# Layer 1's attention: the third and fourth score product one turned chunk forward, the last turned chunk behind the fourth exponential

## The diff under test

The token string of layer 1 is reordered. S2 with E1, and S3 with E2, stand ahead of a chunk that they stood behind, and one C moves from the front part to behind E3 and D3. All six chunks are still turned, in the same order, and the arithmetic is the same. Since every engine follows the list, ScalarE's high part of the last chunk comes behind the fourth exponential, VectorE's low part of it ahead of the next group's first maximum, and the copies of the output come behind the third score in place of ahead of it.

```diff
 INTERLEAVE = ("S0 S1 F E0 D0 C S2 E1 C F D1 C E2 S3 D2 C C E3 D3 F C F".split(),
-              "S0 S1 F F E0 D0 C C E1 S2 C D1 C E2 S3 D2 C C E3 D3 F".split())
+              "S0 S1 F F E0 D0 C E1 S2 C D1 C E2 S3 D2 C C E3 D3 C F".split())
```

## The computation

```python
def attend(q, k, v, mask=None, sink=None):
    s = jnp.einsum('bqhgd,bkhd->bhgqk', q, k).astype(jnp.float32) * (HEAD_DIM ** -0.5)
...
    m = jnp.max(s, axis=-1, keepdims=True)
...
    e = jnp.exp(s - m)
    den = jnp.sum(e, axis=-1, keepdims=True)
...
    p = (e / den).astype(v.dtype)
    return jnp.einsum('bhgqk,bkhd->bqhgd', p, v)

def global_latent_attention(q, k_all, v_all):
    B, T = q.shape[:2]
    nb = T // BLK
    def block(n):
        qb = lax.dynamic_slice_in_dim(q, n * BLK, BLK, axis=1)
        return attend(qb, k_all, v_all)
    out = lax.map(block, jnp.arange(nb))
    return jnp.moveaxis(out, 0, 1).reshape(B, T, -1)
```

## The kernel as it stood

| what | value |
|---|---|
| time, median of 3 runs | 1521.07 us (1517.98 to 1523.14) |
| the profiled execution | 1517.07 us, span 1515.3 us |
| TensorE busy | 1436.7 us, 95% of the span |
| VectorE busy | 1032.7 us, 68% |
| ScalarE busy | 716.1 us, 47% |
| GpSimd busy | 563.4 us, 37% |
| mean granted TensorE clock | 0.987 |

### Its profile

The page is one execution under the profiler, slowest core; times in us unless marked ns, Lnnn a source line. Parts: engine busy times, 40 slices in busy tenths (PEclk is TensorE's granted clock), DMA queues, the critical chain, the costliest instruction groups (busy, mean ns, idle before and its releaser), DMA issues.

```text
span 1515.3 us, 21720 instructions
## 1 busy us (share of the span) xinstructions
PE 1436.7 (95%) x7514; PEld 1176.3 (78%) x7514; DVE 1032.7 (68%) x1645; ACT 716.1 (47%) x1245; POOL 563.4 (37%) x509
## 2 busy tenths in 40 slices
PE   3999999999999999999999699899999999999998
PEld 1887567778888888887788588778778888888886
DVE  2468877567678667757879778888876444445445
ACT  3332676444332333224455645687865544444222
POOL 2231545343232232321134422475533444444443
PEclk9999999999999999999999899999999999999999
DMA  8230740232464346333997222010012333333331
GB/s 355 56 105 30 271 175 28 85 98 85 132 186 152 96 142 194 111 112 119 250 258 170 78 75 71 27 44 1 1 34 65 96 99 97 97 97 111 97 96 70
DMA packets 138257, 169.16 MB, mean 112 GB/s; under 512 B 8308, under 2 KB 96632, under 8 KB 137152
## 3 DMA queue, kind: packets, MB, share of 16 engines
q1 hardware_dynamic: 132928, 159.44, 32.7%
q0 software_dynamic: 4608, 8.39, 3.2%
q10 hardware_dynamic: 640, 0.26, 0.1%
HBM read 165.94 MB, written 2.14 MB: 111 GB/s over the span
## 4 chain that ended last, share of the span: by engine, by line
PE 81%; DVE 8%; ACT 4%; DMA 3%; issue 2%; POOL 1%; SPq 0%; POOLq 0%; DVEq 0%; ACTq 0%
PE ps L572 22%; PE ps L573 22%; PE ps L574 22%; PE ps L1740 4%; PE ps L1544 3%; PE ps L1753 2%; DMA start_w<-in_ada_w_dram 2%; PE ps L1755 2%; DMA fast_more<-in_ffn_w_down_dram 1%; PE ps L1649 1%; ACT prob L1577 1%; PE ps L1066 1%; PE ps L935 1%; ACT pT_hi L1795 0%; DVE fg_lo L2643 0%
## 5 line engine op out<-in xcount | busy, mean ns | idle before, releaser
L564 POOL TENSOR_TENSOR w_lo<-raw,w_hi 128x1024 fp32r<-128x1024 f32 (+1 forms) x116 | 275.9, 2380 | 473.9 <-ACT w_hi L558 473.9
L572 PE MATMUL ps<-hT_hi,w_hi 128*128 128x512 f32 (+1 forms) x1096 | 388.0, 354 | 4.4 <-DVE hT_lo L2166 3.7
L573 PE MATMUL ps<-hT_lo,w_hi 128*128 128x512 f32 (+1 forms) x1096 | 385.6, 352 | 0.0
L574 PE MATMUL ps<-hT_hi,w_lo 128*128 128x512 f32 (+1 forms) x1096 | 383.4, 350 | 0.0
L572 PEld LDWEIGHTS ps<-hT_hi,w_hi 128*128 128x128 f32 x1096 | 207.6, 189 | 41.2 <-DVE hT_lo L2166 5.6
L574 PEld LDWEIGHTS ps<-hT_hi,w_lo 128*128 128x128 f32 x1096 | 207.0, 189 | 28.7
L573 PEld LDWEIGHTS ps<-hT_lo,w_hi 128*128 128x128 f32 x1096 | 207.6, 189 | 26.7
L558 ACT ACTIVATE w_hi<-raw 128x1024 fp32r<-128x1024 f32 (+1 forms) x137 | 142.3, 1041 | 97.0 <-PE ps L574 78.0
L1606 POOL TENSOR_SCALAR prob<-prob,small 128x768 f32<-128x768 f32 (+3 forms) x108 | 85.9, 796 | 116.2 <-DVE small L1597 116.2
L2469 DVE SCALAR_TENSOR_TENSOR conv_b<-ps,convw,conv_b 128x511 f32<-128x511 f32 (+1 forms) x63 | 39.7, 658 | 114.4 <-ACT conv_b L2412 114.4
L572 PE MATMUL ps<-w_hi,hT_hi 128*128 128x512 f32 (+1 forms) x288 | 111.4, 387 | 5.3 <-DVE hT_lo L907 2.9
(11 more groups left out here) (306 smaller groups left out, 2842.3 us busy)
## 6 DMA issues: line engine op xcount, KB each, us to landing
raw<-in_ffn_w_up_dram SPq DMA_DIRECT2D x84, 512.0 KB, 3.8
ada_w_up<-in_ada_w_dram SPq DMA_DIRECT2D x48, 512.0 KB, 4.1
ada_w<-in_ada_w_dram SPq DMA_DIRECT2D x32, 512.0 KB, 4.6
raw<-in_ffn_w_down_dram SPq DMA_DIRECT2D x56, 256.0 KB, 4.5
raw<-in_ffn_w_down_dram SPq DMA_DIRECT2D x21, 512.0 KB, 3.5
fast_more<-in_ffn_w_down_dram SPq DMA_DIRECT2D x38, 256.0 KB, 3.9
start_w<-in_ada_w_dram SPq DMA_DIRECT2D x8, 1024.0 KB, 8.5
raw<-in_ffn_w_down_dram POOLq DMA_DIRECT2D x24, 256.0 KB, 6.0
```

What stands on the lines that cost most here:

```text
L564: by.tensor_tensor(split_to(w_lo, phase, m, width), split_from(phase, m, width), split_to(w_hi, phase, m, width).bitcast(F32), ALU.subtrac ...
L572: nc.tensor.matmul(outp, s_hi, m_hi, start=first, stop=False, skip_group_check=True)
L573: nc.tensor.matmul(outp, s_hi, m_lo, start=False, stop=False, skip_group_check=True)
L574: return nc.tensor.matmul(outp, s_lo, m_hi, start=False, stop=last, skip_group_check=True)
```

## Measured

Change in run time: +0.69%.

The changed kernel took 1530.84 us (median of 6 runs, 1527.45 to 1532.72), against 1520.27 us for the kernel before (6 runs on the same chip): a ratio of 1.0069, 95% interval 1.0056 to 1.0081, so 10.6 us slower. The profiled execution took 1531.97 us, its span 1530.2 us.

A forecast was written before the change was run, and what follows sets the result against it. Layer 1's attention was taken as a TensorE, VectorE and ScalarE relay with little to give; new waits outweigh removed ones, 8 us over the groups, less overlooked slack, so 6 us more: 1527 us, range 1514 to 1536.

The forecast's parts named there:

- the group that was walked through: One layer 1 attention group, one projection product included: a period of about 10.6 us forecast, against 9.95 us before.
- The two old waits nearly go: Layer 1 groups: second score's 0.41 us wait and first turned chunk's 0.23 us nearly vanish, about 0.6 to 1.1 us a group.
- The output copies lose their cover: Before the next product with v: copies (0.78 and 0.86 us) lose the third score's cover, 0.8 us waiting instead of 0.15.
- The third score waits for the first exponential: TensorE: exponential ends some 1.9 us after the reduction begins, one 0.9 us turned chunk covers it, about 1 us of waiting.
- VectorE's last low part delays the first reduction: Next group's first reduction: about 0.6 us of ScalarE and 0.69 us of VectorE ahead, instead of a 0.16 us reciprocal.
- Little loss in groups with projection products: Layer 1: 0.7 us more in 7 or so groups without projection work, 0.5 in 6 more, little where products fill waits.

## Afterwards

### Why the prediction was right, and where a step of it missed

**What made the kernel slower.** The third score product of each group was the work that TensorE did while VectorE (0.86 us) and ScalarE (0.78 us) copied the finished output out of the bank that the next product with v writes. Moved one turned chunk forward, it is done before the copies begin, and TensorE stands 0.64 us in each of 14 groups, 9.0 us in all, where it had stood 0.3 us once. With this score alone moved, and with it VectorE's reduction of it, the kernel took 1530.43 us against 1519.93, that is 10.5 us more, against 10.6 us for the whole change. With a projection product of 0.69 us put into that gap in 6 groups, the changed kernel took 1526.82 us in place of 1530.84, and just those groups grew shorter, from 11.50 to 10.85 us; there only TensorE's order differed. The third score is not all of it: with it alone put back, 6.3 us of the loss stayed, and what is known of this rest stands below.

**Forecast and result.** 1527 us was forecast, within 1514 to 1536; it took 1530.84. The direction, the main mechanism and its place were right; the forecast rise was 6 us and the measured one 10.6. For the group that was walked through, 10.6 us was forecast from 9.95, and it took 10.85. That the sum came as near owes something to chance, since one cost that was named did not come and another that came was not named.

**The two old waits nearly go: right, for what it was worth.** The second score's wait of 0.41 us for the fourth exponential and the first chunk's 0.23 us for GpSimd are gone from the steady groups. But at this size each had stood in five groups only, those without projection products about their first scores; groups with three products had neither. So the gain that was expected of every group could come in a third of them. With only the last chunk moved, the kernel took 1520.03 us against 1519.93, so this part alone earns nothing; put to the kernel that had both scores forward (1532.96 us) it may give some 2 us, but the intervals of the two overlap.

**The output copies lose their cover: right.** 0.8 us was expected in place of 0.15; in the same row, the weight loads of the product with v, it is 0.85 us, and 0.64 us in the matmul row, where the steady groups had none before.

**The third score waits for the first exponential: right in the groups without a projection product ahead of it.** About 1 us was expected. In those groups it was up to 0.67 us in TensorE's matmul row and up to 1.10 us in its weight loads, 0.22 us in the weight loads of two groups with one product ahead, and nothing in groups with two ahead.

**VectorE's last low part delays the first reduction: missed.** It was one of three costs named: 0.6 us of ScalarE and 0.69 us of VectorE ahead of the next group's first reduction, where before "only a 0.16 us reciprocal stood there". That reciprocal itself had waited for the fourth exponential. In the kernel before, the reduction began 1.33 us after its score in the group of the forecast, and in the changed kernel 1.11 us after it; in groups with three products it was 0.90 us in both. With the last chunk alone moved it was 1.68 us, and the kernel lost nothing.

**Little loss in groups with projection products: the step that made the sum short.** The forecast had 0.7 us in 7 groups, 0.5 in 6, and little in the rest, "whose products fill the new waits". Groups without products did lose 0.70 us (9.67 to 10.37). But those with three lost 0.85 us (10.65 to 11.50), and those with one behind their last chunk 0.90 us (9.95 to 10.85). The products stand at the edges of the group, two ahead of the first turned chunk and one ahead of the next first score, and the new gap lies in the middle. They could fill only the wait for the first exponential, and in groups with three products they had filled the two old waits already, so the change took nothing away there. In the weight loads of such a group the product with v waits 0.86 us in place of 0.16, and a turned chunk 0.54 us in place of 0.39: 0.85 us in all. Over 12 groups in a row the loss was 131.59 - 121.90 = 9.7 us, 0.81 us each.

**The fourth score's own price: not named at all.** With the third score back in its place, 1526.21 us, and with the second exponential back as well, 1525.48 us, the kernel stays 5.5 to 6.3 us slow. What is left in the second of these, beside the last chunk, which is free alone, is the fourth score one chunk forward with the third exponential. In its groups with three products, which take 11.35 us in place of 10.65 to 10.75, the fourth score waits 0.27 us for the second exponential (0.70 us in its weight loads), and the last three chunks are turned back to back into two banks, so that the third one's weight loads wait 0.54 us for VectorE to read its bank. The prices don't add up: 10.5 us for the third score alone and about 5.5 for the fourth make 16 us, and both together with the last chunk cost 10.6. That a wait in one place leaves the other engines time to catch up at the next would account for it; no run tested this.

**Order on each engine.** In the trace of after, the fourth score (started at 1052.53) stands behind the product with v that waited until 1051.99, although the second exponential, the one that it needs, had ended at 1050.27 (1049.37 + 0.90). The Trainium skill, page "PSUM — Partial Sum Buffer", section "Engine vs sequencer instructions", says that matmuls start and complete in program order; the trace agrees, and this is why a blocked product stops all work behind it. The Trainium skill, page "Perfetto Trace Analysis", section "Optimization Strategies", advises to optimize the engines that block the critical path when TensorE idles. Here that was not where the time came from: the copies kept their 0.86 and 0.78 us in both kernels, and a changed order of the same work decided whether their time was seen.

### What to carry to other kernels

Before moving a piece of work forward, ask what it covers where it stands: list the waits of the instruction just behind it, and the time at which each of them is met. Filler helped here only between the instruction that starts the wait and the one that suffers it: the same 0.69 us of products left the wait of 0.64 us standing at the edge of the group and removed it in the middle. An order that spaces the refills of two banks (a score between turned chunks) has a use of its own, even where the score could be made earlier. And a wait in the trace is not yet a loss: what it costs is read from the length of the period, and for each kind of period by itself.

### What the runs showed beyond that

The engine that the profile names as the releaser can be wrong by coincidence. Ahead of the last turned chunk the changed kernel shows 0.55 us "<-POOL prob", while the low part that frees the bank, VectorE's, ended at 1055.19 and the weight load began at 1055.31; with the third score and the second exponential put back, the same place reads "<-DVE pT_lo", 0.33 us in TensorE's own row.

That last wait also shows how little a wait may say. In that kernel a group without projection products has it, and the fourth score's weight loads wait 0.46 us besides, yet the group takes 9.84 us, as long as with the fourth score in its old place.
